# Sparse attention stage of a hybrid decoder step: another order of the items' steps on TensorE, ScalarE and VectorE

## The diff under test

Three loops of `stage_sparse` are written in another order. Nothing is computed otherwise, no instruction is added or dropped, and SP's and POOL's lists stay as they are.

- PE, turn t: S(t), T(t-1), then the turning of the next queries (after the second item of a block) or of the sums (after the last), then the spreading of the sums of the block that ended one turn before, then O(t-2). S is no longer one item ahead.
- ACT, turn t: E(t) first, then P(t-1), then the copies of the block's steps.
- DVE, turn t: M(t), the reciprocal if item t-1 was the last of its block, V(t-1), and then N of the block whose last item is t-2. N was before V in its turn and stood one turn later.

```diff
--- before.py
+++ after.py
@@ -1036,18 +1036,19 @@
 
             for n in range(3):
                 take_turn(n)
-            for t in range(NI + 3):
-                j, p = t // REP, t % REP
-                if 1 <= t <= NI:
-                    take_probs(t - 1)
-                if p == 2 and j:
-                    take_spread(j - 1)
-                if p == 3 and j < LAST_J:
-                    take_turn(3 + j)
+            for t in range(NI + 1):
                 if t < NI:
                     exp(t)
-                if p == 0 and j:
-                    take_sums(j - 1)
+                if t >= 1:
+                    j, p = ITEMS[t - 1]
+                    take_probs(t - 1)
+                    if p == 1 and j < LAST_J:
+                        take_turn(3 + j)
+                    if p == REP - 1:
+                        take_sums(j)
+                    if t >= 2 and ITEMS[t - 2][1] == REP - 1:
+                        take_spread(ITEMS[t - 2][0])
+            take_spread(LAST_J)
 
         @block.tensor
         def _(pe):
@@ -1124,21 +1125,20 @@
             turn_keys(0)
             turn_keys(1)
             turn_queries(0)
-            scores(0)
             for t in range(NI + 2):
-                j, p = t // REP, t % REP
+                if t < NI:
+                    scores(t)
                 if 1 <= t <= NI:
                     turn_probs(t - 1)
-                if t + 1 < NI:
-                    scores(t + 1)
+                    j, p = ITEMS[t - 1]
+                    if p == 1 and j < LAST_J:
+                        turn_queries(j + 1)
+                    if p == REP - 1:
+                        turn_sums(j)
                 if t >= 2:
+                    if ITEMS[t - 2][1] == REP - 1:
+                        spread_sums(ITEMS[t - 2][0])
                     outputs(t - 2)
-                if p == 0 and j:
-                    turn_sums(j - 1)
-                if p == 1 and j:
-                    spread_sums(j - 1)
-                if p == 2 and j < LAST_J:
-                    turn_queries(j + 1)
 
         @block.vector
         def _(dve):
@@ -1150,7 +1150,7 @@
                         dve.wait_ge(probs_turned, TURNED[t] + n + 1)
                         nc.vector.tensor_copy(pt[:, t % 2, 1, P * k0:P * (k0 + nk)], pst[n % 2][:, 0:P * nk]).then_inc(taken[1], 1)
 
-            for t in range(NI + 3):
+            for t in range(NI + 2):
                 if t < NI:
                     j, p = ITEMS[t]
                     if t >= 2:
@@ -1170,21 +1170,22 @@
                                                            scale=1.0, scalar=mx[:, t % 2, 0, e:e + 1] if n else NEG,
                                                            op0=ALU.add, op1=ALU.max,
                                                            accum_out=mx[:, t % 2, n, e:e + 1]).then_inc(maxed, 1)
-                j, p = t // REP, t % REP
-                if p == 0 and j:
-                    dve.wait_ge(exped, 2 * REP * j)
-                    if j >= 3:
-                        dve.wait_ge(sums_turned, j - 2)
-                    nc.vector.reciprocal(li[:, (j - 1) % 2, :], ls[:, (j - 1) % 2, :]).then_inc(inverted, 1)
-                if p == 2 and j:
-                    dve.wait_ge(spread_taken, j)
-                    dve.wait_ge(pv_done, REP * j)
-                    if j >= 3:
-                        dve.wait_ge(o_out[(j - 1) % 2], 16 * ((j - 1) // 2))
-                    nc.vector.tensor_tensor(ob[:, (j - 1) % 2, :, :].rearrange("p k n -> p (k n)"), pso[:, :], wide[:, :],
-                                            ALU.mult).then_inc(normed, 1)
                 if 1 <= t <= NI:
+                    j, p = ITEMS[t - 1]
+                    if p == REP - 1:
+                        dve.wait_ge(exped, 2 * REP * (j + 1))
+                        if j >= 2:
+                            dve.wait_ge(sums_turned, j - 1)
+                        nc.vector.reciprocal(li[:, j % 2, :], ls[:, j % 2, :]).then_inc(inverted, 1)
                     take_probs(t - 1)
+                if t >= 2 and ITEMS[t - 2][1] == REP - 1:
+                    j = ITEMS[t - 2][0]
+                    dve.wait_ge(spread_taken, j + 1)
+                    dve.wait_ge(pv_done, t - 1)
+                    if j >= 2:
+                        dve.wait_ge(o_out[j % 2], 16 * (j // 2))
+                    nc.vector.tensor_tensor(ob[:, j % 2, :, :].rearrange("p k n -> p (k n)"), pso[:, :], wide[:, :], ALU.mult
+                                            ).then_inc(normed, 1)
 
 
 OBW = BW + 2 * BH
```

## The program it belongs to

```python
def sparse_attend(q, k_sel, v_sel, valid, dist, table_a):
    ...
    s = jnp.einsum('bqgrd,bqkgd->bqgrk', qg, k_sel).astype(f32) * HEAD_DIM ** -0.5
    ...
    s = jnp.where(valid[:, :, None, None, :], s + bias, NEG)
    p = jax.nn.softmax(s, axis=-1).astype(v_sel.dtype)
    o = jnp.einsum('bqgrk,bqkgd->bqgrd', p, v_sel)
```

## The kernel as it stood

| | us |
|---|---|
| median of 3 runs | 3002.9 (3000.72 to 3003.75) |
| profiled execution | 3002.9, its span 3001.1 |
| PE busy in the span | 2731.5 (91%) |
| the sparse stage | about 164, from 671.7 to 835.7 |

### One profiled run, no edit

The page is one execution under the profiler, slowest core; times in us unless marked ns, Lnnn a source line. Parts: engine busy times, 40 slices in busy tenths (PEclk is TensorE's granted clock), DMA queues, the critical chain, the costliest instruction groups (busy, mean ns, idle before and its releaser), DMA issues. The chain is left out here.

```text
span 3001.1 us, 39704 instructions
## 1 busy us (share of the span) xinstructions
PE 2731.5 (91%) x15960; PEld 2509.0 (84%) x15960; DVE 1249.5 (42%) x2228; ACT 644.7 (21%) x1148; POOL 950.1 (32%) x466
## 2 busy tenths in 40 slices
PE   6789998768982989999999998998899999999999
PEld 5558877755651989999999997987889999999999
DVE  5158887774614432222222226465442222222222
ACT  4242221645521210001000113334320110001000
POOL 3013440003502542243323335323233332243322
PEclk8889999868996999999999999999899999999999
DMA  4112223423134111111111111213211111111112
GB/s 136 72 53 70 84 88 107 147 55 108 47 103 144 67 43 43 42 43 48 42 42 42 48 43 49 76 51 141 74 38 43 49 42 42 42 43 48 42 42 81
DMA packets 109908, 196.49 MB, mean 65 GB/s; under 512 B 24205, under 2 KB 66317, under 8 KB 109517
## 3 DMA queue, kind: packets, MB, share of 16 engines
q1 hardware_dynamic: 109794, 194.97, 20.5%
HBM read 169.92 MB, written 46.06 MB: 72 GB/s over the span
## 5 line engine op out<-in xcount | busy, mean ns | idle before, releaser
L1987 POOL TENSOR_TENSOR unit_low<-unit_raw,unit_high 128x1024 fp32r<-128x1024 f32 x160 | 449.8, 2812 | 1239.0 <-DVE unit_high L1983 1238.3
L2279 DVE TENSOR_TENSOR x_t<-x_t,m_ps 128x1092 f32<-128x1092 f32 x128 | 165.3, 1292 | 523.0 <-PE m_ps L2000 523.0
L2000 PE MATMUL m_ps<-m_hidden_high,unit_high 128*128 128x364 f32 x1536 | 341.4, 330 | 2.9 <-POOL m_hidden_low L2186 2.6
L2000 PE MATMUL m_ps<-xg_high,unit_high 128*128 128x364 f32 x1536 | 340.0, 329 | 0.0
L2000 PE MATMUL m_ps<-m_hidden_high,unit_low 128*128 128x364 f32 x1536 | 339.7, 329 | 0.0
L2000 PE MATMUL m_ps<-xg_low,unit_high 128*128 128x364 f32 x1536 | 338.8, 329 | 0.0
L2000 PE MATMUL m_ps<-m_hidden_low,unit_high 128*128 128x364 f32 x1536 | 338.7, 328 | 0.0
L2000 PE MATMUL m_ps<-xg_high,unit_low 128*128 128x364 f32 x1536 | 338.0, 328 | 0.0
L2213 ACT ACTIVATE m_relu<-m_ps 128x1092 f32<-128x1092 f32 x64 | 69.3, 1084 | 1211.0 <-PE m_ps L2000 1211.0
L2267 DVE TENSOR_TENSOR m_relu<-m_relu,rstd_all 128x1092 f32<-128x1092 f32 x64 | 83.0, 1296 | 583.9 <-ACT m_relu L2213 583.8
L2000 PEld LDWEIGHTS m_ps<-m_hidden_high,unit_high 128*128 128x128 f32 x1536 | 265.5, 188 | 11.7 <-POOL m_hidden_low L2186 7.7
(11 more groups left out here) (332 smaller groups left out, 3890.9 us busy)
## 6 DMA issues: line engine op xcount, KB each, us to landing
unit_raw<-w_units SPq DMA_DIRECT2D x160, 512.0 KB, 3.5
w_raw<-w_in SPq DMA_DIRECT2D x48, 256.0 KB, 2.9
proj_rows<-rows SPq DMA_DIRECT2D x32, 256.0 KB, 2.0
s_win<-win_cache SPq DMA_DIRECT2D x2, 3968.0 KB
sw_rows<-proj_rows SPq DMA_DIRECT2D x16, 384.0 KB, 3.6
proj_rows<-rows SPq DMA_DIRECT2D x36, 128.0 KB, 1.8
select_work<-xt SPq DMA_DIRECT2D x8, 546.0 KB, 3.7
x_t<-xt SPq DMA_DIRECT2D x4, 1092.0 KB, 12.6
```

Of the source, the lines that this page charges most:

```text
L1987: self.nc.gpsimd.tensor_tensor(self.wl[slot][:, :], self.raw[:, slot, :], self.wh[slot][:, :].bitcast(F32), ALU.subtract).then_inc(self.w_ ...
L2000: last = self.nc.tensor.matmul(ps[:, c, 0:CH], w[wslot][:, wk], v[:, k, c, :], start=(k == 0 and n == 0), stop=(k == nk - 1 and n == 2))
L2279: nc.vector.tensor_tensor(d.x[:, n, :, :], d.x[:, n, :, :], ps[s][:, :, 0:CH], ALU.add).then_inc(d.taken[s], 1)
```

## Forecast, written ahead of the run

TensorE was taken as the bound in blocks 4 to 7. The span 3001.1 plus 56, 1.5 for blocks 0 to 3 and 1.8 made about 3061 us; 46 for low clock made 3107, range 3055 to 3125.

## On the chip

Change in run time: +3.0%.

| | before | after |
|---|---|---|
| median, us | 3002.93 | 3090.64 (3088.85 to 3096.7, 4 runs) |
| ratio, 95% interval | | 1.0297, 1.0279 to 1.0315 |
| profiled execution, its span | 3002.9, 3001.1 | 3095.4, 3093.6 |
| the sparse stage | 163.9 | 253.1 (672.0 to 925.1) |
| start of S(17) to the stage's end | 97.5 | 184.1 |

The change costs 87.7 us in the medians. The stage alone is longer by 89.2, and 86.6 of that lie behind the start of S(17), in the blocks where T has four bank loads.

A forecast was written before the change was run, and what follows sets the result against it.

The forecast's parts named there:

- Where the stage is bound, and what would be late next: Blocks 4 to 7: TensorE is the bound, not ACT, which idles 56.1 us before P for T.
- The 0.40 us: Four-bank T: TensorE's wait for P between T's halves in the kernel before, 9.0 us over 16 waits.
- the idle 25.1 us: Sparse stage: TensorE's idle rest, 164.0 - 138.9, taken as all that any order of the same work could win.
- The loop: Blocks 4 to 7: S, M, E, P, T's second half, O, next S; 15 passes of 7.9 to 10.4 us, 55 us more.
- S(17)'s start and blocks 0 to 3: S(17) starts 1.3 us later behind O(14) and turned sums; blocks 0 to 3 add 1.5, between -3 and +6.
- The clock: Blocks 4 to 7: TensorE falls to 1.2 GHz after 4 us gaps at nearly each pass; 46 us.
- three quarters of always low: Blocks 4 to 7: 61 us if the clock is always low, 0 if never; three quarters taken, 46.
- S to M: Each pass: 2.26 us at low clock in place of 1.31; in block 7 S's second stretch also late by 1.7.
- The full-clock loop: Rival for blocks 4 to 7: one-item loop with mostly full clock, 3061 to 3085 us, chance 0.20.
- a clock that is low throughout: Rival: clock doesn't rise within a pass, 3122 us, or 3127 with blocks 0 to 3 high; above 3122, chance 0.08.
- The overlap that makes it faster: Rival: E(t) runs while T(t-1) is turned, ACT no longer idles; 2990 us, chance 0.04.
- the time of 3091: Rival by the skill's warming cost below 1% of span: clock term at most 30 us, time at most 3091.

The follow-up runs named there:

- e1_probs_first: Changed kernel with ACT issuing P(t-1) ahead of E(t) again, the TensorE and VectorE orders left as changed; 3004.05 us, ratio 0.9996.
- e6_fill_24: Changed kernel with 24 unused turned identity squares in TensorE's list before the wait for T's third bank; 3059.77 us, ratio 1.0185.
- e3_probs_first_wide: Changed kernel with ACT issuing P(t-1) ahead of E(t) from turn 17 on alone; 3008.78 us, ratio 1.0012.
- e5_fill_12: Changed kernel with 12 unused turned identity squares in TensorE's list before the wait for T's third bank; 3070.56 us, ratio 1.0224.
- e4_swap_emptiers: Changed kernel with the emptying engines swapped: VectorE empties the banks of e = 0, ACT those of e = 1; 3031.27 us, ratio 1.01.
- e2_exp_first: Kernel before with only ACT's E(t) put ahead of P(t-1), TensorE and VectorE orders as before; 3043.54 us, ratio 1.0127.

## Afterwards

### Why the prediction held, and the term that was mis-sized

**Where the stage is bound, and what would be late next: right.** ACT's 56.1 us did vanish, and the time rose. The idle time belonged to an engine that TensorE kept waiting in blocks 4 to 7; `e1_probs_first` and the changed kernel differ in that order alone, by 3% of the time. Two readings were off, without weight in the sum. The 0.40 us that TensorE waited in T are those of block 7; in block 4 it was 0.73, and 9.0 us in 16 waits are 0.56 on average. And the idle 25.1 us are no bound on what another order can win, since the busy time holds work at low clock.

**The loop: right, 6 us too long.** The pass in block 6 has each of its links in the order that the forecast gives them. It counted 153 us from S(17) to the end at full clock. By `e6_fill_24` it is about 147: a pass without a block step took 7.65 us in block 4 (from 754.70) and 10.19 in block 7 (from 872.55), where 7.9 and 10.4 stood.

**S(17)'s start and blocks 0 to 3: right, in part by luck.** S(17) starts 68.96 us after the stage, 2.5 later than before; 2.8 was forecast, 1.3 for what stands ahead of it and 1.5 for blocks 0 to 3. Against `e1_probs_first` the order of E and P in those blocks costs 1.0 in the changed kernel and 1.9 in `e3_probs_first_wide`. But the 1.5 was taken between -3 and +6 and not worked out. One part of it can be read: TensorE's matmuls behind the late load start 43.0 us into the stage (715.01), 44.0 before (715.74), the one us that an earlier N was to bring.

**The clock: its level right, its price too high.** A clock of 0.6 to 0.9 was forecast, and it was 0.76. The term was 46 us. Measured it is 184.1 - 147 = 37. Added up from the timeline of the changed kernel, each group against the same form at full clock, it is 37 as well:

| three quarters of always low | forecast | measured |
|---|---|---|
| T's second half, 15 times | 8 | 7.8 |
| O, 15 times | 15 | 17.4 |
| S to M, 15 times | 15 | 5.9 |
| steps of the blocks | 4.5 | 5.5 |
| the tail | 3 | 0.2 |

The step that failed is S to M. The forecast took the same share of low clock for every part of TensorE's work in a pass. But T's half and O stand behind the gap first, and S last. Two passes of block 7, from the same timeline:

```profile
891.02 2.99 PE L1081 MATMUL sa_ps_s<-sa_keys_t,sa_queries_t 64*128 64x512 f32 x8
...
893.29 0.69 DVE L1169 CUSTOM_DVE_ANT_0 sa_scores<-sa_ps_s,sa_bias_mask 128x512 f32<-128x512 f32 x1 [1.40 <-PE sa_ps_s L1081]
...
899.21 1.39 PE L1094 MATMUL sa_ps_t<-ident,sa_scores 128*128 128x128 f32 x8 [4.17 <-ACT sa_probs_t L1022]
900.52 3.32 PE L1121 MATMUL sa_ps_o<-sa_probs_t,sa_values 128*64 128x128 f32 x32
903.77 1.99 PE L1081 MATMUL sa_ps_s<-sa_keys_t,sa_queries_t 64*128 64x512 f32 x8
...
905.09 0.69 DVE L1169 CUSTOM_DVE_ANT_0 sa_scores<-sa_ps_s,sa_bias_mask 128x512 f32<-128x512 f32 x1 [3.76 <-PE sa_ps_s L1081]
```

In the second of them O takes 3.32 in place of 1.97, and S behind it 1.99, as at full clock; M starts 1.32 after S. Over the 15 passes S to M took 1.31 to 2.27, 1.70 on average, against 1.31 at full clock. The four S of block 7, for which 1.7 us a pass was taken at always low clock, took 1.99 twice, 2.52 and 2.99, that is 0.4 us too long on average. Even the slowest of them, at 891.02, held M up by 0.96 only, at its start: M's four parts then ran without a pause, so the second stretch of S, which the forecast had late by 1.7, was waited for in no pass. And in the tail the gap is the old 0.40 and the clock full again: O(30) and O(31) take 1.97 each.

Together the loop's 6 and the clock's 9 are 15 us, and the stage came to 253.1 where the parts of the forecast give 267.5. The stage of the samples took 2.8 more in the profiled execution, of which nothing was forecast.

**The rivals.** The full-clock loop is what `e6_fill_24` comes near to: 3059.8, just below the rival's 3061 to 3085. In the changed kernel it didn't come about, and neither did a clock that is low throughout: S has full clock in several passes. The overlap that makes it faster had its condition, M(t) done before T(t-1) begins, met in no pass. The Trainium skill has, in TensorE: Matmul & The Clock Gate, a section on psum-queue depth-cycling: where a kernel goes through banks with short idles between groups of matmuls, the clock swings and throughput is lost by its falling and rising again. The trace agrees: 15 gaps, a clock of 0.76 and some 37 us lost behind them. Part 1 of that page in the Trainium skill puts the price of warming up below 1% of a typical kernel's span. Measured against the whole that is just exceeded, 37 of 3091 us or 1.2%; that the time of 3091 which the forecast worked out by it is the measured one is luck, two misses of 6 and 7 us that cancel.

**What stays open.** How the low clock splits over the passes isn't settled: of passes alike in gap and work, one has a slow S (771.16, 2.76 us) and another a slow O instead, and in two (768.82 and 813.79) T's second half still has full clock and the fall comes behind it. And `e5_fill_12` and `e6_fill_24` shorten the gap and add work at once; that the shorter gap rather than the added work keeps the clock up is suggested by `e4_swap_emptiers`, which adds none and has 0.96 at gaps of 1.4 to 2.0, but its passes are shorter too.

### What to carry to other kernels

Idle time that one engine spends waiting for the engine that is the bound is not there to be won; ask first what the bound engine waits for. When an instruction is moved ahead of another on an in-order engine, follow what the one now behind was about to release: if the bound engine stands in the middle of an operation for it, all that is queued there closes into a loop over one item, and its length can be added up from rows of the old trace. Put the clock's price mostly on the work that comes first behind the gap, and not evenly on all of the pass.

### What the runs showed of the hardware

The granted clock was lower the longer the gaps were. From S(17) on the granted clock was 0.76 with gaps of 3.7 to 4.3 us, 0.86 with 2.2 to 2.9, 0.94 with 1.2 to 2.8, 0.96 with 1.0 to 2.0, and 1.00 with 0.4 to 0.7 (the changed kernel, `e5_fill_12`, `e2_exp_first`, `e4_swap_emptiers` and `e6_fill_24`, the kernel before). Each figure is from one profiled execution, and that of `e5_fill_12` is 9.5 us above its median. The work between the gaps differs among these kernels too, so this is what was seen together, not a law of the gap alone. 24 turned squares a pass that nobody uses, 2.8 us of work in a 4 us gap, made the kernel 34 us faster.
